# Second expert matrix loaded as two successive rows for each partition

### What is the reference?

```python
def expert_block(args):
    xb, e = args
    hcat = xb @ w1[e] + b1[e]                 # w1[e]: 1024 x 2048
    glu = jnp.minimum(hcat[:, 0::2], SWIGLU_LIMIT)
    lin = jnp.clip(hcat[:, 1::2], -SWIGLU_LIMIT, SWIGLU_LIMIT)
    act = glu * jax.nn.sigmoid(SWIGLU_ALPHA * glu) * (lin + 1.0)
    return act @ w2[e] + b2[e]                # w2[e]: 1024 x 1024
```

### What was edited?

Unit v of w2 holds rows 256v to 256v+255. Before, partition p received rows 256v+p and 256v+128+p, two separate stretches of 4 KB. Now partition p receives rows 256v+2p and 256v+2p+1, which lie one behind the other in memory, one stretch of 8 KB. The k-th matmul of the down projection thus contracts over the even or the odd rows of a unit, and the transposes take the even or the odd columns of each 256 columns of the activation instead of 128 neighbouring ones. Numbers of transfers, bytes, matmuls and transposes stay as they are.

```diff
             def load_down(e, odd, v):
                 dst = odd_slot[v] if odd else expert_ring[:, 8 + v, :]
-                sp.dma_start(dst.rearrange("p (a n) -> p a n", a=2),
-                             w2[0, e, v * 2 * P:(v + 1) * 2 * P, :].rearrange("(a p) n -> p a n", p=P)
+                sp.dma_start(dst, w2[0, e, v * 2 * P:(v + 1) * 2 * P, :].rearrange("(p a) n -> p (a n)", a=2)
                              ).then_inc(odd_loaded[v] if odd else expert_loaded[8 + v], 16)
...
             def turn_act(done):
                 for q in range(4):
-                    last = nc.tensor.transpose(ps[:, 7, q * P:(q + 1) * P], actb[:, q * P:(q + 1) * P], ident[:, :])
+
+                    first = (q // 2) * 2 * P + q % 2
+                    last = nc.tensor.transpose(ps[:, 7, q * P:(q + 1) * P], actb[:, first:first + 2 * P - 1:2],
+                                               ident[:, :])
                 last.then_inc(done, 1)
```

### What does the profiler show before the change?

How to read it: one execution, slowest core, us unless ns; L and a number is a source line. 1 busy time by engine, 2 the same in 40 slices (tenths; PEclk the granted TensorE clock), 3 DMA queues, 4 the chain that set the end, 5 groups by cost and what they waited for, 6 DMA issues and landing times.

```text
span 1306.2 us, 18327 instructions
## 1 busy us (share of the span) xinstructions
PE 1154.0 (88%) x6982; PEld 560.3 (43%) x6983; DVE 406.6 (31%) x733; ACT 262.2 (20%) x388; POOL 187.8 (14%) x104
## 2 busy tenths in 40 slices
PE   6769899899389999998888898999998989999986
PEld 6757788788233333333232333333333333333332
DVE  6986884522611121211111122112111221112112
ACT  6254334444500010100000011001000110001002
POOL 7474344754200000000000000000000000000000
PEclk9979999999699999999999999999999999999999
DMA  7343222596489999999999999999999999999995
GB/s 231 113 121 105 81 97 98 179 352 241 157 328 402 418 418 418 418 417 418 418 418 417 417 417 417 418 422 418 418 417 417 417 417 419 418 418 418 418 418 231
DMA packets 93140, 444.13 MB, mean 340 GB/s; under 512 B 8716, under 2 KB 8760, under 8 KB 60216
## 3 DMA queue, kind: packets, MB, share of 16 engines
q1 hardware_dynamic: 92584, 441.65, 84.6%
q0 software_dynamic: 528, 2.10, 0.6%
HBM read 442.67 MB, written 1.05 MB: 340 GB/s over the span
## 4 chain that ended last, share of the span: by engine, by line
PE 33%; DMA 29%; SPq 21%; DVE 12%; issue 3%; ACT 2%; DVEq 0%; ACTq 0%
DMA expert_ring<-in_w_dram 29%; SPq L364 13%; PE ps L1539 10%; PE ps L1236 8%; SPq L368 7%; PE ps L1561 6%; PE ps L1322 2%; PE ps L1570 2%; PE ps L1524 1%; DVE expert_ring L836 1%; DVE front_ring L1098 1%; DVE expert_ring L917 1%; DVE A_lo L804 1%; PE ps L1440 1%; PE ps L1415 1%
## 5 line engine op out<-in xcount | busy, mean ns | idle before, releaser
L1539 PE MATMUL ps<-expert_ring,front_ring 128*64 128x512 f32 x2048 | 476.7, 604 | 77.8 <-DMA expert_ring<-in_w_dram 60.9
L1539 PEld LDWEIGHTS ps<-expert_ring,front_ring 128*64 128x64 f32 x2048 | 135.0, 137 | 396.6 <-issue 218.7
L476 POOL TENSOR_TENSOR w_lo<-front_ring,w_hi 128x1024 fp32r<-128x1024 f32 x68 | 166.2, 2444 | 138.6 <-ACT w_hi L538 136.9
L1181 DVE TENSOR_SCALAR front_ring<-ps 128x512 f32<-128x512 f32 x32 | 22.1, 692 | 472.4 <-PE ps L1483 472.4
L769 ACT ACTIVATE front_ring<-front_ring 128x512 f32<-128x512 f32 x32 | 20.1, 629 | 502.3 <-DVE front_ring L1181 502.3
L1561 PE MATMUL ps<-expert_ring,front_ring 128*64 128x512 f32 x512 | 113.4, 595 | 0.7
L1195 DVE CAST front_ring<-bias_rows 128x64 bf16 x32 | 6.2, 195 | 245.9 <-PE ps L1561 245.9
L538 ACT ACTIVATE w_hi<-front_ring 128x1024 fp32r<-128x1024 f32 x68 | 70.9, 1051 | 39.1 <-PE ps L1236 38.9
L1236 PE MATMUL ps<-A_hi,w_hi 128*128 128x256 f32 x192 | 58.2, 303 | 22.6 <-POOL w_lo L476 12.6
L1570 PE MATMUL ps<-front_ring 64*128 64x512 f32 x264 | 65.6, 615 | 0.6 <-DVE front_ring L1198 0.6
L1561 PEld LDWEIGHTS ps<-expert_ring,front_ring 128*64 128x64 f32 x512 | 36.5, 137 | 68.2 <-issue 68.2
(11 more groups left out here) (256 smaller groups left out, 1282.9 us busy)
## 6 DMA issues: line engine op xcount, KB each, us to landing
expert_ring<-in_w_dram SPq DMA_DIRECT2D x319, 1024.0 KB, 20.8
KxT<-in_w_dram SPq DMA_DIRECT2D x16, 1024.0 KB, 23.6
qxT<-in_w_dram SPq DMA_DIRECT2D x16, 1024.0 KB, 24.5
Vx<-in_w_dram SPq DMA_DIRECT2D x16, 1024.0 KB, 25.3
hnT<-in_w_dram SPq DMA_DIRECT2D x16, 1024.0 KB, 22.5
front_ring<-in_w_in_dram SPq DMA_DIRECT2D x28, 512.0 KB, 3.5
front_ring<-in_wkv_x_dram SPq DMA_DIRECT2D x16, 512.0 KB, 3.6
front_ring<-in_w_out_dram SPq DMA_DIRECT2D x8, 512.0 KB, 3.7
```

The lines of the kernel that those rows point to most:

```text
L476: step(nc.gpsimd.tensor_tensor(w_lo[:, w % RING, :], raw[:, w % RING, :], w_hi[:, w % RING, :].bitcast(F32), ALU.subtract), lo_ready, w + 1)
L1539: last = nc.tensor.matmul(ps[64 * j:64 * j + 64, 4 + c, :], src[:, k, :], expert_ring[:, k, j * 1024 + c * GW:j * 1024 + (c + 1) * GW], st ...
```

### How long did it take before?

| | before |
|---|---|
| median of three executions | 1304.64 us (1303.06 to 1306.34) |
| profiled execution, time / span | 1308.16 us / 1306.2 us |
| TensorE matmul busy | 1154.0 us (88%) |
| VectorE busy | 406.6 us (31%) |
| ScalarE busy | 262.2 us (20%) |
| GpSimd busy | 187.8 us (14%) |
| DMA moved | 444.13 MB in 93140 packets, mean 340 GB/s |
| packets under 2 KB / under 8 KB | 8760 / 60216 |
| chain that ended last | PE 33%, DMA 29%, SPq 21%, DVE 12% |
| mean granted clock | 0.974 |

### What happened to the run time?

Faster: a run takes 0.58% less time than it did.

| | before | changed |
|---|---|---|
| median, us (runs) | 1305.86 (6) | 1298.06 (6) |
| lowest to highest, us | 1303.06 to 1307.64 | 1296.16 to 1300.20 |
| ratio to before, 95% interval | | 0.9942 [0.9927, 0.9957] |
| span of the profiled execution | 1306.2 | 1298.3 |

The account below looks back on a forecast made before the run. The prediction took expert-matrix transfers to bound the kernel from 400 to about 1281 us. Saving 0.22 to 0.24 us for about 29 experts gave 6.4 to 7.0 us; about 6.4 us less made 1298.2 us, range 1295.5 to 1302 us.

Parts of the forecast that it names:

- The bound: From 400 to about 1281 us expert-matrix transfers set the pace, 418 GB/s; up-projection matmuls idle about 0.55 us before each w1 unit.
- The reading of w2 against w1: Expert loads: 30.12 us less twelve units at 2.49 us leaves 0.24 us for four w2 units, some 0.06 us each.
- its sum: Whole kernel: 0.22 to 0.24 us for about 29 experts, 6.4 to 7.0 us; taken as about 6.4 us less.
- The number of experts: Expert loop: about 29 experts gain; loads ahead of 400 us are bound by other work and give nothing.
- The forecast gain: Whole kernel: about 6.4 us less, giving 1298.2 us.
- The transposes: Activation's four turns, 0.63 us together: even doubled they fit idle time, except the last expert, adding 0.6 us at the end.
- The strongest rival: Expert stream: the 0.24 us is turnover between matrices, so no gain; costlier tail turns leave 1305.5 us; no separate chance given.

### Why was the prediction right?

**The main cause.** The kernel is faster because each packet costs a DMA engine time of its own, each engine has 32 packets fewer for an expert, and the DMA rate sets the pace of the expert loop. Loading w2 in packets of 8 KB instead of 4 KB moves the same bytes in 16384 packets fewer; the rate rises from 418 to 422 GB/s and an expert takes 29.82 us instead of 30.12 us. With the new rows kept but the 8 KB cut again into two packets, the kernel took 1305.65 us and 30.12 us an expert, as the kernel before (ratio 1.0029 [0.9996, 1.0062]): it is the packets, and not where the rows lie in memory.

**The cost of one packet.** A unit in packets of 8 KB is 128 packets, 8 on average for each of the 16 engines, so an expert's four w2 units are 32 packets for each engine at 8 KB, 64 at 4 KB and 128 at 2 KB:

| kernel | more packets for an engine and expert | us an expert | more than changed, over the packets |
|---|---|---|---|
| changed, all 8 KB | 0 | 29.82 | |
| w2 in 4 KB (the kernel before, or the same rows cut) | 32 | 30.12 | 0.30 us, 9.4 ns |
| w1 in 4 KB | 64 | 30.42 | 0.60 us, 9.4 ns |
| w2 in 2 KB | 96 | 30.72 | 0.90 us, 9.4 ns |

All three give 9.4 ns a packet. The mean recorded time of one packet between 430 and 1270 us of the traces goes the same way:

```
w2 at 2 KB:    88.6 ns for 2 KB
kernel before: 163.4 ns for 4 KB, 313.9 ns for 8 KB
```

Twice 163.4 ns is 12.9 ns over 313.9 ns, and twice 88.6 ns is 13.8 ns over 163.4 ns. The recorded times add up to a DMA share a little over 1, so they overlap somewhat, and the 9.4 ns from the pace of the experts is the better figure. The Trainium skill, page "DMA: Bandwidth & Descriptors", section "Why small descriptors are slow (HBM only)", names two costs of this kind, about three cycles of an internal bus for each packet and 32 bytes of descriptor metadata. With the fabric clock of 850 MHz of the same page the three cycles alone would be an estimated 3.5 ns. The traces agree in the form, a fixed cost for each packet, and show 9.4 ns in all for it; the measurement decides the size. They do not divide it between causes.

**Not the issuing of the transfers.** The number of packets could also count because SyncE's queue issues them too slowly. The profiles speak against it, though no run tested it by itself: with w2 in 2 KB packets the DMA share was 1.02 to 1.03 from 400 to 1250 us, and a transfer into the ring of expert buffers landed 17.4 us after its issue (median), so the engines had work waiting.

**The bound was right.** The prediction said that only the transfer rate counts after 400 us, from a DMA share of 1.02 throughout and from about 0.55 us that it said the matmuls waited before each unit of w1. The wait is there for five of the eight units, 0.4 to 0.6 us; the matmuls of the first three follow one another without one, which leaves the bound as it is. The changed kernel keeps that picture: the waits of the up projection's matmuls for the DMA fell from 60.9 to 49.3 us, and the DMA share is still 1.01. TensorE set the pace only of experts whose units were there already (26.3 to 27.4 us for the first few and for three in the middle, 875.34 to 955.55 us before), while the transfers ran on at 418 GB/s.

**The reading of w2 against w1 was right in kind and small by a fifth or more.** The prediction took 12 units at 2.49 us, the pace of w1, from an expert's 30.12 us and found 0.24 us for w2's smaller pieces; its sum then took 0.22 us, the lower end of its range, for which it gave no reason. The changed kernel shows 0.30 us. The pace of a unit is 2.485 us (29.82 us over 12), and 0.005 us too much, times twelve, is the missing 0.06 us: half of it came from reading one gap of four units, 9.95 us, which gives 2.4875, and half from rounding that to 2.49. The rates agree with the 0.30 us: 30.12 us times 418 over 422 is 29.83 us.

**The number of experts held.** The prediction counted 29; 29 times 0.30 us is 8.7 us, and the stretch from the second to the last turn of the activation, 30 experts, became 8.9 us shorter. Between the two profiles 0.9 us of it is lost at the start of the loop, which varies from run to run, and 0.1 us in the tail.

**The closeness of the time is luck in part.** The forecast gain was 6.4 us and the measured one 7.8 us. The time of 1298.2 us still came close to the measured 1298.06 us, because it was counted from the 1304.64 us of three executions, and over six the kernel before has a median of 1305.86 us, 1.2 us more. The direction, the mechanism and the order of the size are not luck.

**The transposes were right to be left out.** The prediction allowed them to double. They went from 0.63 to 0.72 us for four. Where an expert runs at TensorE's pace it does take that much longer (434.76 minus 408.41 is 26.35 us before, 435.77 minus 409.33 is 26.44 us after), but the transfers run on at their own rate below, and TensorE waits for them again from about 528 us on, and after the three experts in the middle. With the transposes alone the kernel took 1306.57 us, ratio 1.0002 [0.9965, 1.0038].

**The strongest rival fell.** It held that what an expert takes beyond twelve units at the pace of w1 belongs to the turnover between matrices. With w1 in 4 KB packets and the same turnovers, w1's own units slowed from 2.49 to 2.56 us and the kernel took 1313.21 us; in the changed kernel, with the turnovers but no w2 packet of 4 KB left, an expert takes 29.82 us, twelve units at 2.485 us, and nothing is left over.

### What carries over to other kernels?

Where a loop runs at the rate of the DMA engines, count the packets each engine handles, not only the bytes: with a steady transfer of equal units the pace of one unit against another gives the cost of a packet, and packets saved times that cost is the gain. A contraction over rows can take them in any order, so a weight can be laid out with successive rows on one partition if the other operand is turned to match; here that cost 0.09 us an expert on TensorE, which waited longer than that for the transfers. Take the term over a whole period of the loop, since 0.005 us in a unit's pace was a fifth of this gain (0.06 of 0.30 us an expert).

### What did the runs show of the hardware?

- A packet costs 9.4 ns beyond its bytes on a saturated DMA engine, the same from 8 to 4 KB and from 4 to 2 KB, and for both matrices: an expert took 29.82, 30.12, 30.42 and 30.72 us with 0, 32, 64 and 96 packets more for an engine. The mean recorded times are 313.9, 163.4 and 88.6 ns for 8, 4 and 2 KB.
- Whether a partition's two rows lay side by side or half a unit, 512 KB, apart in memory made no difference to the rate in packets of 4 KB, 418 GB/s in both.
- The weight load of a 128x128 float32 transpose took half as long again when the transpose read every second float. In the kernel before and then the changed one, min/median/max ns:

```profile
L1546 PEld LDWEIGHTS ps<-ident,front_ring x128: 139/141/143, 376.9 to 1287.1; 128*128 128x128 f32 x128
L1546 PE MATMUL ps<-ident,front_ring x128: 272/273/307, 376.9 to 1287.3; 128*128 128x128 f32 x128
```

```profile
L1547 PEld LDWEIGHTS ps<-ident,front_ring x128: 194/209/221, 377.2 to 1279.2; 128*128 128x128 f32 x128
L1547 PE MATMUL ps<-ident,front_ring x128: 281/283/366, 377.2 to 1279.3; 128*128 128x128 f32 x128
```

The median load went from 141 to 209 ns and the matmul behind it from 273 to 283 ns; with the strided transposes alone in the kernel before they were the same 209 and 283 ns. The Trainium skill, page "SBUF — State Buffer", section "Door 1: The DMA port swizzle", says that a stride of up to four fp32 values is free by 16-byte lines; for this weight load at a stride of two the trace shows it is not, and the measurement decides.
